# Query and key tiles ahead of the second part's adaLN blocks, which go one behind each half tile of the mixer's pairs

## What was changed

The loads of the four query and key tiles `IN[1]` to `IN[4]` now follow each other with no adaLN block between them, and the adaLN blocks 4 to 12 stand one behind each half tile of the pairs, from `IN[5]` to `IN[13]`. TensorE uses the blocks in that order. On TensorE the last two blocks of the first part also mix differently with the turning of rows and with idle products. On ScalarE and VectorE the splitting of `IN[2]`, `IN[3]` and `IN[4]` moves ahead of filter work. The number of loads is the same; there are three idle products fewer.

```diff
@@ stream
-        put_ada(4)
-        put_ada(5)
         for i in range(1, 4):
             put_in(columns(w_in, base_q + TW * i, TW)[0])
-            if i < 3:
-                put_ada(5 + i)
+        BETWEEN = [(0, 0), (0, 1), (1, 0), (1, 1), (2, 0), (2, 1), (3, 0), (3, 1), (4, 0)]
         PAIR_COLUMNS = (base_v, 0, HW, 2 * HW, base_o)
         for i, c0 in enumerate(PAIR_COLUMNS):
             for h, t in enumerate(halves(w_in, c0)):
                 put_in(t)
-                if h == 0:
-                    put_ada(8 + i)
+                if (i, h) in BETWEEN:
+                    put_ada(4 + BETWEEN.index((i, h)))
@@ ScalarE
             filter_sines(0)
+            high(IN[2])
             filter_sines(1)
-            high(IN[2])
             take_proj(1, two_heads(qT, 0))
             high(IN[3])
+            take_proj(2, two_heads(qT, 1))
+            high(IN[4])
             eng.wait_ge(f_tap, 1)
...
-            take_proj(2, two_heads(qT, 1))
-            high(IN[4])
@@ VectorE
             filter_args(0)
+            low(IN[2])
...
             filter_args(1)
-            low(IN[2])
+            low(IN[3])
...
             ins.then_inc(f_tap, 1)
+            low(IN[4])
             link(v_.memset(rowq[:, 4:8, :], 0.0))
-            magnitudes(0)
-            magnitudes(1)
-            low(IN[3])
...
-            low(IN[4])
+            magnitudes(0)
+            magnitudes(1)
             eng.wait_ge(ld_h2, 16)
             normalised(0)
             low(IN[5])
@@ TensorE
-            ada(2)
-            turn_rows(0)
+            ada_half(4)
+            turn_half(0, 0)
+            ada_half(5)
+            turn_half(0, 1)
+            ada_half(6)
             eng.wait_ge(idr_ok, 1)
-            ada_half(6)
-            idle_products(1, 5)
+            idle_products(1, 4)
             ada_half(7)
             idle_products(1, 3)
             ada_cols(0)
-            idle_products(1, 13)
-            ada_half(8)
-            idle_products(1, 5)
-            ada_half(9)
+            idle_products(1, 15)
...
-            ada(5)
+            proj(2, IN[2], None)
...
-            ada(6)
-            proj(2, IN[2], None)
+            proj(3, IN[3], None)
+            proj(4, IN[4], None)
             eng.wait_ge(pz, 6)
             for r in range(2):
                 eng.wait_ge(f_sum, r + 1)
                 mm(bank[6 + r][:, :], ones[:, :], mags[:, r, :], True, True).then_inc(f_mm, 1)
-            proj(3, IN[3], None)
-            ada(7)
-            proj(4, IN[4], None)
             mixer_half(5, 0)
-            ada(8)
+            ada(4)
             mixer_half(5, 1)
+            ada(5)
...
             mixer_half(7, 0)
-            ada(9)
+            ada(6)
...
             mixer_half(7, 1)
+            ada(7)
...
             mixer_half(9, 0)
-            ada(10)
+            ada(8)
...
             mixer_half(9, 1)
+            ada(9)
...
             mixer_half(11, 0)
+            ada(10)
+            mixer_half(11, 1)
             ada(11)
-            mixer_half(11, 1)
```

## The program it belongs to

```python
mod = (jax.nn.silu(cond) @ w_ada + b_ada)            # adaLN: 1024 x 6144 per layer, two layers
sh1, sc1, g1, sh2, sc2, g2 = jnp.split(mod, 6, axis=-1)
xm = rmsnorm(x, norm1_g) * (1 + sc1) + sh1            # needs the first part of mod alone
u = xm @ w_in                                         # hyena v, x1, x2 | q, k, v, o | gates
y_hy = hyena_mixer(u[..., :3 * HY_W], ...)            # filters from sines, scaled by a column sum, FFT products
h, C, n, m = mlstm_bidir(q, k, v, gates, ...)
y = jnp.concatenate([y_hy, h], axis=-1) @ w_out
x = x + g1 * y                                        # needs the second part of mod
# then a dense SwiGLU, then a layer of attention and a SwiGLU of 8 experts, 2 for each token
```

## Baseline

| | |
|---|---|
| median of 3 runs | 1340.38 us (1338.95 to 1342.03) |
| profiled execution, its own time | 1338.81 us |
| its span in the trace | 1337.0 us, granted clock 0.992 |
| PE / DVE / ACT busy | 96% / 76% / 62% of the span |
| DMA, whole span | 413.89 MB, mean 310 GB/s |
| chain that ended last, by engine | PE 82%, DVE 7%, DMA 6%, ACT 3% |
| loads of adaLN tiles | 88 of 512.0 KB, 6.7 us from issue to landing |
| loads of input projection tiles | 28 of 512.0 KB, 7.9 us from issue to landing |

### Profiler output for the unedited kernel

How to read it: one execution, slowest core, us unless ns; L and a number is a source line. 1 busy time by engine, 2 the same in 40 slices (tenths; PEclk the granted TensorE clock), 3 DMA queues, 4 the chain that set the end, 5 groups by cost and what they waited for, 6 DMA issues and landing times.

```text
span 1337.0 us, 16115 instructions
## 1 busy us (share of the span) xinstructions
PE 1286.3 (96%) x6217; PEld 1016.1 (76%) x6217; DVE 1017.7 (76%) x978; ACT 826.8 (62%) x962; POOL 88.9 (7%) x94
## 2 busy tenths in 40 slices
PE   5999998999999989999999999999999999999986
PEld 1676656788886777788888888888888888888875
DVE  0584787544446864689898888898888898888897
ACT  2444364544445374677777777777777777777763
POOL 1102100000001000000000000000000000000282
PEclk9999999999999999899999999999999999999999
DMA  9979979866656654499999999999999999999992
GB/s 349 343 268 288 354 233 301 298 217 218 218 182 216 201 166 151 157 319 372 372 379 367 354 379 376 375 377 358 368 378 377 378 375 346 379 378 375 386 371 84
DMA packets 291189, 413.89 MB, mean 310 GB/s; under 512 B 15533, under 2 KB 223688, under 8 KB 291044
## 3 DMA queue, kind: packets, MB, share of 16 engines
q1 hardware_dynamic: 282048, 391.23, 84.0%
q0 software_dynamic: 5520, 17.36, 4.0%
q10 hardware_dynamic: 3540, 4.21, 0.9%
HBM read 404.09 MB, written 5.55 MB: 306 GB/s over the span
## 4 chain that ended last, share of the span: by engine, by line
PE 82%; DVE 7%; DMA 6%; ACT 3%; issue 1%; SPq 1%; POOL 0%; DVEq 0%; ACTq 0%
PE bank L2031 79%; DMA raw<-in_w_ada 3%; DVE w_lo L571 3%; PE bank L2387 2%; DMA raw<-in_ev_w_in 1%; ACT w_hi L564 1%; PE bank L2087 1%; ACT arena L1258 1%; SPq L694 1%; DMA raw<-in_moe_w 1%; DMA Gb<-gate_rows 0%; DVE sml L1801 0%; DVE arena L1381 0%; DMA gate_rows<-stage 0%; DVE x L1728 0%
## 5 line engine op out<-in xcount | busy, mean ns | idle before, releaser
L571 DVE TENSOR_TENSOR w_lo<-raw,w_hi 128x2048 fp32r<-128x2048 f32 (+1 forms) x238 | 548.2, 2305 | 152.9 <-ACT w_hi L564 143.1
L564 ACT CAST w_hi<-raw 128x2048 fp32r<-128x2048 f32 (+1 forms) x238 | 451.7, 1899 | 118.1 <-PE bank L2031 75.5
L2031 PE MATMUL bank<-w_hi,x_hi 128*128 128x512 f32 x1072 | 429.7, 401 | 4.7 <-DVE w_lo L571 2.5
L2031 PE MATMUL bank<-w_hi,x_lo 128*128 128x512 f32 x1072 | 419.1, 391 | 0.0
L2031 PE MATMUL bank<-w_lo,x_hi 128*128 128x512 f32 x1072 | 417.5, 389 | 0.0
L2031 PEld LDWEIGHTS bank<-w_hi,x_hi 128*128 128x128 f32 x1072 | 201.4, 188 | 48.4 <-issue 5.5
L2031 PEld LDWEIGHTS bank<-w_hi,x_lo 128*128 128x128 f32 x1072 | 201.2, 188 | 44.4
L2031 PEld LDWEIGHTS bank<-w_lo,x_hi 128*128 128x128 f32 x1072 | 201.9, 188 | 38.7 <-issue 0.2
L571 DVE TENSOR_TENSOR w_lo<-arena,w_hi 128x2048 fp32r<-128x2048 f32 x88 | 203.7, 2314 | 32.8 <-ACT w_hi L564 32.4
L564 ACT CAST w_hi<-arena 128x2048 fp32r<-128x2048 f32 x88 | 168.6, 1916 | 29.5 <-PE bank L2031 28.9
L2031 PE MATMUL bank<-w_hi,g_hi 128*128 128x512 f32 x440 | 172.5, 392 | 6.5 <-DVE g_lo L1683 6.5
(11 more groups left out here) (314 smaller groups left out, 914.1 us busy)
## 6 DMA issues: line engine op xcount, KB each, us to landing
raw<-in_moe_w SPq DMA_DIRECT2D x352, 512.0 KB, 6.1
arena<-in_moe_w SPq DMA_DIRECT2D x176, 512.0 KB, 6.1
raw<-in_w_ada SPq DMA_DIRECT2D x88, 512.0 KB, 6.7
raw<-in_ff_w SPq DMA_DIRECT2D x66, 512.0 KB, 4.5
raw<-in_ev_w_in SPq DMA_DIRECT2D x28, 512.0 KB, 7.9
raw<-in_at_w_qkv SPq DMA_DIRECT2D x12, 512.0 KB, 5.2
raw<-in_ev_w_out SPq DMA_DIRECT2D x8, 512.0 KB, 4.7
Gb<-gate_rows POOLq DMA_DIRECT2D x8, 512.0 KB, 5.3
```

The costliest lines, as they stand in the source:

```text
L564: nc.scalar.copy(w_hi[t % SPL][:, c], place[:, c]).then_inc(hi_ok, 1)
L571: nc.vector.tensor_tensor(w_lo[t % SPL][:, c], raw_slot(n)[0][:, c], w_hi[t % SPL][:, c].bitcast(F32), ALU.subtract).then_inc(lo_ok, 1)
L2031: return pe.matmul(out, lhsT, rhs, start=start, stop=stop)
```

## On the chip

Change in run time: +2.8%.

The changed kernel took 1377.4 us (median of 4 runs, 1374.63 to 1378.07) against 1341.2 us before (median of 4, the three runs given above and one more): ratio 1.0275, 95% interval 1.0259 to 1.0291, so 36 us slower. Its profiled execution took 1378.07 us, with a span of 1376.3 us. It lies 39.3 us above the profiled execution of the kernel before, a little more than the medians do.

The account below looks back on a forecast made before the run. It took the supply of weights through the ring of four raw tiles as the bound: about 25 us of idle queue, then a 78 us queue-bound stretch ending 23 us late, a little regained, giving 1360 us, range 1346 to 1373.

Parts of the forecast that it names:

- the load queue would starve between the projections: Between the projections, 47 to 83 us: three tiles (10 us) loaded, hence about 25 us of idle load queue.
- the projections' gain would be lost ahead of the pairs: At the projections: they end about 11 us sooner on TensorE, yet the second pair starts no earlier than before.
- the second pair would start near 101 us: On TensorE at the second pair: start near 101 us as before, with the load queue nine tiles behind.
- the pairs would then be bound by the queue at its full rate: In the pairs: 20 tiles and about 6 MB of other loads, 27 MB at 346 GB/s, 78 us, ending near 179.
- the lag that the forecast named: At the second pair's start, near 101 us: the load queue, before issued up to IN[9], is nine tiles behind.
- everything behind would move as a block, and a little come back: Behind the pairs: all later work shifts together by the 23 us, less a little because VectorE's chains are ahead.

## Looking back

### Why the prediction was wrong in size, and in its cause

The direction was right, and the predicted 1360 us was 17 us short. The main cause of the 36 us is a round trip through the ring of four raw tiles, the buffers through which all weights are loaded strictly in order. A tile of the input projection is free again when ScalarE and VectorE have split it; an adaLN block is two tiles, and each is free when TensorE has used it. With one adaLN block behind each half tile of the pairs, a period is three tiles: an input tile and two adaLN tiles. The tile four places ahead of an input tile is then the second adaLN tile of the period before last, which is free only when TensorE, in program order, is through that half tile and its block. Before, a period was four tiles (input, two adaLN, input), so an input tile took the slot of an earlier input tile, which VectorE frees ahead of TensorE. In the changed kernel a load is issued at TensorE's pace, needs 11 to 12 us, then 1.9 us on ScalarE and 2.3 us on VectorE, and TensorE waits for it, or for work behind it on ScalarE, with one half tile and one block to do in between.

What shows it: with the loads and their order unchanged, and each adaLN block used by TensorE ahead of its half tile and not behind it, the time from the split of the first half tile of the pairs (`IN[5]`) to that of the eighth (`IN[12]`) fell from 88.8 to 69.1 us (60.2 before), and the kernel from 1377.4 to 1356.4 us.

Point by point:

- That the load queue would starve between the projections was right: about 25 us of idle queue were foretold, and its share from 47 to 84 us was 0.35 at 112 GB/s, which is some 24 us idle. Three tiles were issued in that time, as foretold.
- That the projections' gain would be lost ahead of the pairs was right as well. `IN[5]` was split at 81.31 us for 82.41 before, because the normalising of the filters stands ahead of it on VectorE.
- That the second pair would start near 101 us, as before, was near: 104.7. The queue was then seven tiles behind the kernel before, not nine (by the tile it issued at 100.65 us).
- The step that failed was that the pairs would then be bound by the queue at its full rate, "27 MB at 346 GB/s, are 78 us". The queue did not run at that rate (287 GB/s, share 0.88, from 104.7 to 187.8 us), and bytes were not the main thing waited for. With three quarters of the bytes of adaLN blocks 4 to 12 left out in both kernels, the changed one was still 32.7 us slower (1368.1 for 1335.5 us). With the queue fed and the period of three tiles kept, the stretch from `IN[5]` to `IN[12]` took 88.7 us, and the kernel 1386.1. With the starved queue kept, and the pairs in their old period of four tiles, it took 63.4 us.
- That the stretch took 83.1 us, not far from the 78 foretold, is in part luck. The forecast counted 27 MB, and about 24 MB were moved; these would be 69 us at 346 GB/s. A count that was too high stood in for part of a round trip that was not in the sum. With the blocks ahead, the same stretch did take 67.3 us, at 353 GB/s.
- So the queue's rate is the next limit, and the lag that the forecast named is not free. The kernel with the blocks ahead, its queue full, is still 13 us over the kernel before. The one with the starved queue and the old period took 1362.4 us: it lost 3 us in the pairs and 15 us behind them, where four more blocks stood. That these losses are the lag is argued; no run fed the queue between the projections and also had the blocks ahead.
- That everything behind would move as a block, and a little come back, was not so: from `IN[12]` to the first output tile it took 63.3 us for 56.0. A load of adaLN tiles stands in the chain there in both kernels, 16.6 us long for 8.8 before; in the changed kernel it is issued when TensorE has used a tile of ada(12). No run took this part by itself, so its cause is open.
- The sum had no term for the clock. In the stretch from the second pair on, 28.8 us longer than before, TensorE waited 16.3 us more, did 5.8 us of work for three more blocks, and lost some 6.7 us (an estimate) because products behind the waits ran slowly.

The engines' order had a price of its own in the kernels with blocks 4 to 7 back between the projections, where the third projection stands ahead of the filter taps and of block 6. With the old period in the pairs, such a kernel took 1359.5 us. From `IN[5]` to `IN[12]` it took 59.9 us, but began 18 us late, since an input tile waited for the slot of that block, used at 70.0 us.

### What to carry to other kernels

In a ring that is filled strictly in order, do not ask only how many bytes are due: name, for each tile, the tile whose slot it takes, and the engine that frees it. Some tiles are freed late, by the last engine of the chain. Where the next tile that has a long way to go (load, split, product) takes the slot of such a tile, loading ahead turns into a round trip. Whether it does is set by the period of the pattern against the depth of the ring: here a period of four tiles in a ring of four was safe, and a period of three was not. The cheapest cure found here was to let the last engine use the late tiles first, while it would wait for the slow ones anyway. It gave back 21 of the 36 us, and the kernel was still 13 us slower than before.

### What the runs showed of the hardware

A load of an input tile took 11.3 to 12.3 us from issue to landing where the chain shows it, against a median of 8.4 us for these loads in the whole changed kernel. Even with the loads of adaLN blocks 4 to 12 cut to a quarter, such loads in the chain took 10.8 and 10.2 us. The Trainium skill ("Trainium Kernel Development and Optimization", Key Constraints) says that loads issued from the SP, ACT and POOL queues run on the same 16 DMA engines and interleave; that fits loads that take longer in company, but no run here took the other queues away.

TensorE ran slowly after a wait, which the prediction had no term for. The timeline of the changed kernel at its first pair:

```profile
83.65 0.80 PE L2028 MATMUL bank<-w_hi,x_hi 128*128 128x512 f32 x1 [8.48 <-DVE w_lo L568]
84.24 0.63 PE L2028 MATMUL bank<-w_lo,x_hi 128*128 128x512 f32 x1
84.67 0.63 PE L2028 MATMUL bank<-w_hi,x_lo 128*128 128x512 f32 x1
...
90.27 0.39 PE L2028 MATMUL bank<-w_hi,x_hi 128*128 128x512 f32 x1
90.50 0.39 PE L2028 MATMUL bank<-w_lo,x_hi 128*128 128x512 f32 x1
```

After 8.48 us without work the products start 0.43 us apart, and 0.23 us apart after eight of them: the lower and the higher of TensorE's two clock levels, 1.2 and 2.4 GHz. Over the span the granted clock was 0.979 of full speed, for 0.992 before. The Trainium skill ("TensorE: Matmul & The Clock Gate", Part 1) says that the throttled state is the default and activity releases it, and the trace agrees in that the products here are slow behind a wait and fast after more work. Eight slow products cost 8 x 0.20 = 1.6 us at this place, which stands ahead of the round trips. Two more places follow waits in the pairs: behind 2.66 us without work the granted clock was 0.84 (114.97 to 125.00 us), and behind 4.89 us it was 0.73 (141.70 to 154.45 us), where the kernel before had 1.00. The clock thus came with the waits and made them dearer, by the 6.7 us estimated for the stretch; it is not the main cause.
